# Norm ahead of the feed-forward with its token sums read from PSUM, and the samples' down-projection in four column groups

**Profiler page.** The page is one execution under the profiler, slowest core; times in us unless marked ns, Lnnn a source line. Parts: engine busy times, 40 slices in busy tenths (PEclk is TensorE's granted clock), DMA queues, the critical chain, the costliest instruction groups (busy, mean ns, idle before and its releaser), DMA issues. The chain is left out here.

```text
span 2816.7 us, 43725 instructions
## 1 busy us (share of the span) xinstructions
PE 2571.2 (91%) x17008; PEld 2285.1 (81%) x17008; DVE 1318.6 (47%) x2220; ACT 965.6 (34%) x1782; POOL 1085.2 (39%) x782
## 2 busy tenths in 40 slices
PE   5889999999679999999996878888859999999998
PEld 5769999999479999997885768767549999998886
DVE  4243544354532233227883352655562232224886
ACT  4431122121532222224446342544552222222443
POOL 5003322233377777762004201100177777775000
PEclk8899999999789999999997899999879999999999
DMA  4221011110113333336431221101002433335352
GB/s 141 60 61 54 16 54 54 39 32 23 46 53 105 117 110 108 102 103 213 149 103 48 68 83 30 24 8 57 24 15 94 122 102 108 104 123 191 117 172 81
DMA packets 238926, 233.33 MB, mean 83 GB/s; under 512 B 24865, under 2 KB 180705, under 8 KB 238753
## 3 DMA queue, kind: packets, MB, share of 16 engines
q1 hardware_dynamic: 234624, 227.23, 26.0%
q10 hardware_dynamic: 4160, 4.19, 0.5%
HBM read 188.05 MB, written 45.35 MB: 83 GB/s over the span
## 5 line engine op out<-in xcount | busy, mean ns | idle before, releaser
L790 POOL TENSOR_TENSOR w_lo<-w_raw,w_hi 128x1024 fp32r<-128x1024 f32 x62 | 146.5, 2370 | 993.3 <-ACT w_hi L786 993.3
L1284 POOL TENSOR_TENSOR w_ring_l<-w_sum,w_ring_h 128x512 fp32r<-128x512 f32 x176 | 245.8, 1397 | 125.4 <-ACT w_ring_h L1056 125.4
L2438 PE MATMUL ps<-up_T_0dt.float32r,w_ring_h 128*128 128x264 f32 x1408 | 288.0, 286 | 6.5 <-POOL w_ring_l L1284 4.9
L2438 PE MATMUL ps<-up_T_1dt.float32r,w_ring_h 128*128 128x264 f32 x1408 | 286.8, 285 | 0.0
L2438 PE MATMUL ps<-up_T_0dt.float32r,w_ring_l 128*128 128x264 f32 x1408 | 286.6, 285 | 0.0
L1420 DVE TENSOR_TENSOR up_u<-ps,up_p 128x528 f32<-128x528 f32 x88 | 62.3, 708 | 444.3 <-PE ps L2438 444.3
L2494 PE MATMUL ps<-w_ring_h,x_ring_h 128*128 128x512 f32 x616 | 245.8, 399 | 10.5 <-DVE x_ring_l L1420 10.5
L2494 PE MATMUL ps<-w_ring_l,x_ring_h 128*128 128x512 f32 x616 | 245.2, 398 | 0.0
L2494 PE MATMUL ps<-w_ring_h,x_ring_l 128*128 128x512 f32 x616 | 245.2, 398 | 0.0
L1284 POOL TENSOR_TENSOR w_ring_l<-w_block,w_ring_h 128x512 fp32r<-128x512 f32 x132 | 169.9, 1288 | 186.3 <-ACT w_ring_h L1056 186.3
L2438 PE MATMUL ps<-up_B_0dt.float32r,w_ring_h 128*128 128x264 f32 x1056 | 222.5, 292 | 21.0 <-ACT up_p L814 21.0
(11 more groups left out here) (293 smaller groups left out, 5402.5 us busy)
## 6 DMA issues: line engine op xcount, KB each, us to landing
w_block<-in_w_ffn_in_dram SPq DMA_DIRECT2D x176, 256.0 KB, 4.8
w_down_rows<-in_w_ffn_out_dram SPq DMA_DIRECT2D x44, 512.0 KB, 3.6
gated_rows<-gated SPq DMA_DIRECT2D x88, 256.0 KB, 2.3
x<-gated_rows SPq DMA_DIRECT2D x88, 256.0 KB, 6.5
y_stream<-in_w_ffn_out_dram SPq DMA_DIRECT2D x68, 256.0 KB, 2.8
w_raw<-in_w_in_hgrn_dram SPq DMA_DIRECT2D x52, 256.0 KB, 4.5
y_keep<-in_w_ffn_out_dram SPq DMA_DIRECT2D x44, 256.0 KB, 5.2
w_down_row_sums<-w_down_rows SPq DMA_DIRECT2D x42, 256.0 KB, 2.0
```

Source lines behind the costliest of these rows:

```text
L790: nc.gpsimd.tensor_tensor(slot(1, s), raw[:, z, :], slot(0, s).bitcast(F32), ALU.subtract).then_inc(w_lo, 1)
L1284: return nc.gpsimd.tensor_tensor(out, a, b, ALU.subtract)
L2438: ins = mmul(ps[:, b0 + g, 0:HC // 2], ring[a][r][:, P * k:P * k + P], xo[b][:, k, HC // 2 * g:HC // 2 * g + HC // 2], start=UP_START[q] a ...
```

**Old kernel.**

| | us |
|---|---|
| median of 3 runs (2810.0 to 2812.73) | 2810.47 |
| the profiled execution's time / its span | 2818.5 / 2816.7 |
| TensorE busy | 2571.2 (91%) |
| VectorE / ScalarE / GpSimd busy | 1318.6 / 965.6 / 1085.2 |
| `sample_down`, one pass of 512 columns (176 of them) | 0.605 median |
| a T sum of 128x512 on VectorE in `up_norm`, from 763.10 in the first layer | 1.64 |
| a gain product of 128x512 read from PSUM, from 768.24 | 0.68 |

**Reference program.**

```python
x = x + concat([tok, mo], -1) @ w_out[i]
gu = rmsnorm(x, norm_ffn[i]) @ w_ffn_in[i]       # 1024 -> 2 * 2816
g, u = split(gu, 2, axis=-1)
x = x + (silu(g) * u) @ w_ffn_out[i]             # 2816 -> 1024
```

**Change tried.** T1, T2 and T3 are formed by VectorE from the transposed rows in PSUM, in one instruction that multiplies by the gain and subtracts (one per 128 features), instead of from gained copies in SBUF. The rows' reciprocal goes between T2 and B22. ScalarE scales the next row tile before it writes a tile's high parts of the T sums, and issues the weights' high parts of products 1 and 3 and the copy of P1 within the norm. GpSimd's two weight low parts go ahead of the last tile; the last tile's low parts of T3 and B22, and that of T4, are VectorE's. TensorE runs product 0 ahead of the last two transposes and product 2 right behind them, and waits for parts of the last tile one by one. `sample_down` puts its 1024 output columns on four groups of 32 TensorE columns, 256 each, instead of two of 512, and the last sums of the samples follow.

```diff
 VectorE
-                    tt(at_("T1", 1), at_("T1", 0), at_("T3", 0), ALU.subtract)
-                    tt(at_("T2", 1), at_("B22", 1), at_("T1", 1), ALU.subtract)
-                    tt(at_("T4", 1), at_("T2", 1), at_("T3", 1), ALU.subtract)
-                    tt(at_("T3", 1), at_("B22", 1), at_("T1", 0), ALU.subtract)
+                    def gained_less(out, z, b):
+                        for k in range(KH):
+                            ins = stt(out[:, k], src[z][:, k], col(gain + KH * z + k), b[:, k], ALU.mult, ALU.subtract)
+                        return ins
...
+                    gained_less(at_("T1", 1), 0, at_("T3", 0)).then_inc(zV.sem, 1)
+                    gained_less(at_("T2", 1), 1, at_("T1", 1)).then_inc(zV.sem, 1)
+                    between()        # the reciprocal of tile p
+                    tt(at_("B22", 1), src[1], col(gain + KH, KH).unsqueeze(2).to_broadcast([P, KH, n])).then_inc(zV.sem, 1)
+                    tt(at_("T4", 1), at_("T2", 1), at_("T3", 1), ALU.subtract).then_inc(zS if i == NPT else nG.sem, 1)
+                    gained_less(at_("T3", 1), 0, at_("B22", 1)).then_inc(nG.sem, 1)
...
+                wait(dve, nH, r0 + NT - 1, "hi")
+                for o in ("T3", "B22"):
+                    c = HS1 + P * 3
+                    tt(top[o][1][:, :, c:c + P], stage[o, 1][:, :, c:c + P], top[o][0][:, :, c:c + P].bitcast(F32),
+                       ALU.subtract).then_inc(zL.sem, 1)
+            def t4_lo(L):            # called behind the first chunk's U2
+                wait(dve, zA, L, "t4")
+                tt(top["T4"][1], stage["T4", 1], top["T4"][0].bitcast(F32), ALU.subtract).then_inc(zL.sem, 1)
 ScalarE
-                    if p >= 2:
+                    if p >= 2 and ORD[p - 2] < 4:
                         his(p - 2)
                     if p < NT:
                         A(xnf[0:m, r % 2, :], x[0:m, i, :], ACT.Copy, nX, r, "xn", scale=nrstd[0:m, r:r + 1])
+                    if p >= 2 and ORD[p - 2] >= 4:
+                        his(p - 2)
+                    if p == NT - 1:
+                        for q in (1, 3):
+                            w_hi_of(NCH * L, 0, q, NK * L + 1)
+                        A(P1S, ps[:, 4:6, 0:HC // 2], ACT.Copy, uA, NCH * L, "c1")
 GpSimd
-                        for o in ("B22", "T2", "T3", "T1"):
+                        for o in ("T2", "T1", "B22", "T3") if p < NT - 1 else ("T2", "T1"):
...
+                    if p == NT - 2:
+                        end()        # the weights' low parts of products 1 and 3
 TensorE
+                early(0)
+                after(NT)
+                after(NT + 1)
+                early(2)
...
-                    for n in range(2):
-                        ins = mmul(ps[TS * n:TS * n + TS, 6, :], gated...[:, HS0:HS0 + TS], wdown[:, 512 * n:512 * n + 512], ...)
+                    for n in range(4):
+                        ins = mmul(ps[TS * n:TS * n + TS, 6, 0:256], gated...[:, HS0:HS0 + TS],
+                                   wdown[:, 256 * n:256 * n + 256], ...)
```

More of the change, by code:

```diff
@@ L262, in hybrid_step @@
                                 for z, n in enumerate(("up_p1", "up_u2", "up_u3", "up_c22", "up_gate"))]
-        fix = over("x_sample_half", o_w01, 512)
+        fix = over("x_sample_quarters", o_w01, 768)
         gated = over("gated", o_w01 + 20 * HC, 2 * HC)[:, :].rearrange("p (h t) -> p h t", h=2)
@@ L347, in hybrid_step @@
         down_loaded, spilled = sem("w_down_loaded"), sem("gated_stored")
-        zV, zA, zP = Steps(sem("up_sums_vec"), ["t1", "t2", "t4", "t3"]), Steps(sem("t4_act"), ["t4"]), Steps(sem("t4_pool"), ["t4"])
+        zV, zA = Steps(sem("up_sums_vec"), ["t1", "t2", "b22"]), Steps(sem("t4_act"), ["t4"])
+        zL, zT2 = Steps(sem("up_lo_vec"), ["t3", "b22", "t4"]), sem("t2_lo_pool")
+        zS = sem("t4_sample_vec")
         uP, uS = Steps(sem("up_pe"), [f"p{q}" for q in range(7)]), Steps(sem("sample_down_pe"), ["o"])
@@ L767, in _ @@
                 if half == 0:
-                    sp.wait_ge(sample_added, 2 * 3)
+                    sp.wait_ge(sample_added, 2 * 5)
                     sp.dma_start(y_sample.rearrange("b t d -> (b t) d"), x[0:TS, NPT, :]).then_inc(stored_y, 16)
@@ L847, in norms @@
                         elif t == NPT:
-                            act.wait_ge(sample_added, 3)
+                            act.wait_ge(sample_added, 5)
                         else:
@@ L995, in pair, with up_norm @@
                         prompt_hi(p, (s - 4) // 2)
-            def up_norm(L, r0, first):
+            def up_norm(L, r0, first, w_hi_of):
                 def norm_up_in(r, i, m):
@@ L1007, in hi @@
                 def hi(o, c, n, z=1):
-                    nc.scalar.activation(top[o][0][:, :, c:c + n], stage[o, z][:, :, c:c + n], ACT.Copy)
+                    return nc.scalar.activation(top[o][0][:, :, c:c + n], stage[o, z][:, :, c:c + n], ACT.Copy)
                 def own_hi(o, z, c, n):
@@ L1016, in his @@
                         c, n = (P * i, P) if i < 4 else (HS0, HS1)
-                        wait(act, nG, r, "g1")
+                        wait(act, nG, r, "g1" if i < 4 else "g0")
                         own_hi("B11", 0, c, n)
@@ L1021, in his @@
                         c, n = (HS1 + P * (i - 4), P) if i < NPT else (0, HS1)
[L1022 to L1025, removed]
+                        wait(act, zV, pair_of(L, i), "t2")
+                        hi("T2", c, n)
+                        hi("T1", c, n)
+                        wait(act, zV, pair_of(L, i), "b22")
+                        hi("B22", c, n)
+                        wait(act, nG, r, "g1")
+                        ins = hi("T3", c, n)
                     ins.then_inc(nH.sem, 1)
@@ L1037, in up_norm @@
                         A(xnf[0:m, r % 2, :], x[0:m, i, :], ACT.Copy, nX, r, "xn", scale=nrstd[0:m, r:r + 1])
+                    if p >= 2 and ORD[p - 2] >= 4:
[3 more added lines that the diff above has]
+                            w_hi_of(NCH * L, 0, q, NK * L + 1)
+                        wait(act, uP, NCH * L, "p0")
+                        act.wait_ge(out_ready, OUTG * FOUT0[L])
+                        A(P1S, ps[:, 4:6, 0:HC // 2], ACT.Copy, uA, NCH * L, "c1")
                 wait(act, nT, r0 + NT - 1, "tr")
@@ L1072, in window @@
                         wait(act, uV, c - 1, "s4")
-                    A(P1S, ps[:, 4:6, 0:HC // 2], ACT.Copy, uA, c, "c1")
+                        A(P1S, ps[:, 4:6, 0:HC // 2], ACT.Copy, uA, c, "c1")
                     own(4, 0)
@@ L1096, in ffn @@
                     w_hi_of(N, 0, q, NK * L + 1)
-                up_norm(L, NORM_FFN[L], FOUT0[L] - 1)
-                for q in (1, 3):
-                    w_hi_of(N, 0, q, NK * L + 1)
+                up_norm(L, NORM_FFN[L], FOUT0[L] - 1, w_hi_of)
                 act.wait_ge(out_ready, OUTG * FOUT0[L])
@@ L1284, in sub_, with up_norm @@
                 return nc.gpsimd.tensor_tensor(out, a, b, ALU.subtract)
-            def up_norm(L, r0, middle):
+            def up_norm(L, r0, middle, end):
                 for p in range(NT):
@@ L1297, in up_norm @@
                         c, n = (HS1 + P * (i - 4), P) if i < NPT else (0, HS1)
-                        for o in ("B22", "T2", "T3", "T1"):
+                        for o in ("T2", "T1", "B22", "T3") if p < NT - 1 else ("T2", "T1"):
                             ins = sub_(top[o][1][:, :, c:c + n], stage[o, 1][:, :, c:c + n],
                                        top[o][0][:, :, c:c + n].bitcast(F32))
+                            if p == NT - 1 and o == "T2":
+                                ins.then_inc(zT2, 1)
                     ins.then_inc(nP.sem, 1)
@@ L1303, in up_norm @@
                         middle()
-                wait(pool, zA, L, "t4")
-                sub_(top["T4"][1], stage["T4", 1], top["T4"][0].bitcast(F32)).then_inc(zP.sem, 1)
+                    if p == NT - 2:
+                        end()
             def ffn(L):
@@ L1311, in w_sum @@
                     a, b, sign = {1: (wblk[4 * e + 2], wblk[4 * e + 3], 1), 2: (wsum[0], wblk[4 * e], -1),
-                                  3: (wblk[4 * e], wblk[4 * e + 2], -1), 4: (wblk[4 * e + 1], wsum[1], -1)}[k]
+                                  3: (wblk[4 * e + 2], wblk[4 * e], -1), 4: (wblk[4 * e + 1], wsum[1], -1)}[k]
                     if k == 2:
@@ L1363, in ffn, with first_los @@
                 w_lo_of(N, 0, 2, 1)
-                up_norm(L, NORM_FFN[L], first_sums)
-                w_lo_of(N, 0, 1, 2)
-                w_lo_of(N, 0, 3, 3)
+                def first_los():
+                    w_lo_of(N, 0, 1, 2)
+                    w_lo_of(N, 0, 3, 3)
+                up_norm(L, NORM_FFN[L], first_sums, first_los)
                 window(N, 0, NK * L + 1, first=True)
@@ L1722, in up_norm, with half_one @@
             def up_norm(L, r0, gain, o, scaled):
-                def gains(p):
+                def half_one(p):
```

(92 more changed lines are left out.)

**Predicted.** TensorE was taken to set the end in both places, with GpSimd then limiting the norm. Some 22 us from the norms and 13 to 19 from the samples' output made about 38 us less: 2772 us, range 2757 to 2790.

**Effect.** New time over old: 0.9828, so faster.

The kernel after takes 2761.77 us (median of 4 runs, 2760.24 to 2763.36) beside 2810.23 us (4 runs); the ratio is 0.9828, with a 95% interval from 0.9811 to 0.9845. That is 48.5 us less, with the time inside the predicted range.

The account below looks back on a forecast made before the run.

Parts of the forecast that it names:

- GpSimd becomes the limit: Norm ahead of each feed-forward: with TensorE's idle stretch filled, GpSimd's work sets the third product's start, at about 789 us.
- 14 us earlier: First layer's norm: the third product starts at about 789 instead of 803.2 us, with GpSimd's low parts at 1.55 us each.
- About 2.5 us a layer lost to the clock: Third product's start: TensorE, having waited, may run at clock 0.50; twelve more steps at half clock cost about 2.5 us.
- T4's low part may hold the fifth product for 0 to 2 us: Feed-forward's start: T4's low part, now on VectorE behind the third product, may delay the fifth by 0 to 2 us.
- the 22 that were put down: Norms of both layers: net gain of 10 to 12 us a layer, some 22 us in all.
- Products 0 and 2 fill the idle stretch: Norm ahead of each feed-forward: products 0 and 2 go where TensorE idled, 32.2 and 21.0 us over both layers.
- 0.3 to 0.43 us in each of 44 chunks, 13 to 19 us: Samples' output in the loop: four overlapping column groups halve the streams, saving 13 to 19 us on TensorE's own path.
- The way to a slower kernel: Samples' output: groups don't overlap, 0.98 becomes 1.8 us, 36 us more, 2825 us; chance of slower by over 0.2%: 0.03.

**Why the prediction was right, and which terms were too small.**

**The main cause.** The change takes 48.5 us, from 2810.2 to 2761.8 us. By the traces, 30.6 us of it come out of the two norms and 19.9 us out of the two feed-forward loops. In the norm VectorE forms each row tile's T sums, and GpSimd writes their low parts, up to the one that the third product to run (number 1, with the operand T2) waits for. The rows of the first layer show when the last T sum and the third product came, and how long GpSimd took from its last weight sum to that product:

| us, first layer | transposes .. last T sum | last T sum .. third product | GpSimd, last weight sum .. third product (idle in it) |
|---|---|---|---|
| before | 51.4 | 13.3 | 37.4 (7.7) |
| after | 42.1 | 5.8 | 20.8 (0) |
| after, sums from SBUF again | 50.3 | 4.1 | 25.9 (1.8) |
| after, GpSimd's end as before | 42.1 | 12.0 | 27.1 (0) |
| after, both undone | 50.3 | 12.2 | 34.0 (3.6) |

The main cause stands in the last column: GpSimd's queue sets the third product, and the change shortens it in two ways. The sums from PSUM end sooner, so that GpSimd no longer idles for them, and they leave its own subtractions faster. With the sums formed from gained copies in SBUF again, twelve low parts took 19.8 us instead of 16.5, GpSimd idled for 1.8 us, and the kernel took 2778.5 us. The other way is what no longer stands in the queue: with GpSimd's last low parts put back on it, ahead of the weights', the kernel took 2780.5 us. With both undone the norm took 86.1 and 85.9 us, 14.2 and 13.8 more than after, which is nearly all of the 14.5 and 16.0 that the change took off it, and the kernel 2795.4 us; the kernel before with the new column groups alone had 85.8 and 88.1 us and 2793.2 us.

**"GpSimd becomes the limit": right.** The prediction let the third product start when GpSimd has done its last weight sum, three tiles of four low parts, two weight low parts and T2 of the last tile. The trace after shows that queue, without a gap for 20.8 us, and TensorE's wait of 10.06 us ended by it.

**"14 us earlier": the term was too small by 2.8 and 1.7 us.** Measured from the norm's first transposes the third product came 16.8 and 15.7 us earlier. A low part had been put at 1.55 us, as it took before beside VectorE's sums. In the kernel after it takes 1.25 us, and of a tile's four only that of B22 takes 1.73 us, beside T4, the one sum left with two operands in SBUF: the four have 2.50 + 1.73 + 1.26 = 5.5 us and not 6.2. The prediction took the price of an instruction from rows in which a neighbour slowed it that the change sends elsewhere.

**"About 2.5 us a layer lost to the clock": right once, wrong once.** In the first layer the third product ran at the higher clock before and at the lower after, and the stretch behind its start grew by 2.3 us. In the second layer it had begun at the lower clock before too (0.50 between 2110 and 2115), so nothing was lost: 24.1 us became 23.8. So 2.5 us had been charged that the second layer didn't cost, and only its rows could have shown that; the prediction read the first layer's alone and doubled the loss.

**"T4's low part may hold the fifth product for 0 to 2 us": it held nothing.** It ran on VectorE from 784.43 for 2.35 us, to 786.78; the product that takes it, number 5 and the sixth to run, began at 790.51, and TensorE had matmuls without a gap around it. Net the norm gave 30.6 us instead of the 22 that were put down. (The prediction's own terms, 14 less 2.5 less 0 to 2, make 9.5 to 11.5 us a layer, 21 in the middle for both, where it wrote 10 to 12 and 22; the difference is small beside the miss.)

**"Products 0 and 2 fill the idle stretch": true, and worth nothing by itself.** With ScalarE's and TensorE's old order put back alone, the norm took 72.1 and 72.0 us beside 71.9 and 72.1. The third product then started 2.6 us later in the first layer, but straight behind product 2 and at the higher clock (1.00); in the kernel after it starts sooner, behind a wait, at the lower (0.50). With the other two parts in place, what TensorE did while it waited for GpSimd didn't matter to when the loop began. The kernel took 2769.0 us; by the traces what that is above 2761.8 lies outside the norm, and the intervals of the two ratios to the kernel before overlap (0.9825 to 0.9859, 0.9811 to 0.9845).

**"0.3 to 0.43 us in each of 44 chunks, 13 to 19 us": right, at its upper end.** One output of the samples holds TensorE for 0.57 us instead of 0.98. 0.41 times 44 is 18.0 us; the loops gave 19.9, and with four groups their length differs by up to 2.7 us a layer between runs. With the two groups put back alone the kernel took 2783.4 us, 21.6 more, with the loops at 450.9 and 451.9 us; with four groups alone in the kernel before it took 2793.2 us, 20.6 less. The way to a slower kernel was four groups that don't overlap, put at 1.8 us an output; the 0.57 us rule it out.

**What stays open.** Runs differ by several microseconds in the stretch ahead of the first norm, which no variant touches (its end lies between 730.4 and 738.5 us), and why stays open; so times of single variants are good to a few microseconds, and the distances between marks are the surer measure. Both parts undone cost the norm 1.2 us more than the sum of each: GpSimd then idles a second time for 1.81 us, but that this is all of it was read from the rows and not tested. The new order was undone as a whole, so what each of its moves is worth isn't shown.

**What to carry to other kernels.**

Where one engine's queue ends a wait, ask both what stands in it and what makes its instructions slow: here GpSimd's shorter queue and VectorE's sums from PSUM, which leave GpSimd's work faster, were worth 6 to 7 us a layer each, and filling the third engine's wait added nothing to them. Put the instruction that a waiter needs ahead of those that it doesn't, and hand the rest to an engine that has come to its end. Take the price of an instruction from rows that have the neighbours that it will have, and read every layer's rows before a loss is doubled.

**What the runs showed of the hardware.**

A sum on VectorE with both operands in SBUF is slowed by GpSimd's work, and slows it in turn. The timeline of the kernel before, first layer:

```profile
777.91 0.69 DVE L1420 TENSOR_TENSOR up_T_1dt.float<-up_B_1dt.float,up_T_1dt.float 128x512 f32<-128x512 f32 x1
...
778.25 1.48 POOL L1284 TENSOR_TENSOR up_B_1dt.float32r<-up_B_1dt.float,up_B_0dt.float32r 128x512 fp32r<-128x512 f32 x1 [3.65 <-ACT up_B_0dt.float32r L1025]
778.64 1.65 DVE L1420 TENSOR_TENSOR up_T_1dt.float<-up_T_1dt.float,up_T_1dt.float 128x512 f32<-128x512 f32 x1
```

The first sum, begun while GpSimd stood idle, has 0.69 us; the next, of the same shape and beside GpSimd's low part, 1.65. GpSimd's low part has 1.48 us here and up to 1.74 in the run with all sums from SBUF again, where in the kernel after it takes 1.25 beside sums from PSUM. The same sum with one operand in PSUM, in four instructions of 128 elements, has 1.12 or 1.13 us a tile in the kernel after, with GpSimd at work all the while: it has a higher price by itself and the lower one here. The Trainium skill, "SBUF — State Buffer", section "Who interferes with whom", says that a VectorE instruction with two SBUF inputs contends with a GpSimd instruction that reads SBUF and one with at most one SBUF input, outside the 2-port perf modes, doesn't; the rows agree, with 1.65 and 1.13 us.

Four groups of 32 TensorE columns work at a time in plain float32: one pass of 256 columns takes 0.39 us (the median of 352), and eight hold the engine for 0.57 us; four passes of 512 in two groups hold it for 0.98. The Trainium skill, "TensorEngine Tiling (Array Packing)", section "Available Configurations", lists 128x32 as four tiles; the trace agrees, and the 0.57 us are 0.08 us more than half of 0.98.
